# Operand slots counted from the end of each up-projection run, the last weighting moved ahead of the last sum, and uneven output pieces

## The chip, the cores and the metric

The kernel runs on one core of one Trainium2 chip. The metric is device time in microseconds (us) of one execution, the median of the runs. Five engines work side by side, each through its own list of instructions: PE multiplies matrices into eight PSUM banks, DVE (vector) and ACT (scalar) prepare operands and move results, POOL does little here, and SP issues the DMA transfers. They wait for each other by semaphores.

## The reference, cut to what matters

Two transformer blocks over 256 tokens of width 2048, float32. The change touches only the second block's feed-forward part and the final norm:

```
h2 = rmsnorm(x, ffn_norm_g)
x  = x + (silu(h2 @ w_gate) * (h2 @ w_up)) @ w_down     # width 5632
return rmsnorm(x, final_norm_g)
```

## The kernel before

**Numbers in two parts.** Each float32 operand of a product is split into a high part (rounded to the fast matmul format) and a low remainder; a product is three matmuls: high with high, high with low, low with high. ACT makes the high part of a weight tile (line 787 for a *unit* of 128x1024, line 1188 for an *op* of 128x512), DVE then makes the low part (line 1332 for a unit, line 2068 for an op). Both parts live in `w_two`, four unit slots, or the same memory as eight op slots: op slots 2u and 2u+1 are unit slot u. The loaded weights themselves lie elsewhere (`w_raw`, `cst`).

**Order of the part.** The width of 5632 is done in three parts. Each part is a *run* of up and gate projections in steps of 512 columns (3, 4 and 3 steps for runs 0, 1 and 2) and then a *down* projection of that part (`down2_0` to `down2_2`), which adds into `x`. Ahead of run 0 stands `up2_0`, the first step done in plain units.

**A step of a run** has 41 ops in a fixed list. A few K-tiles are multiplied by a seven-product scheme (Strassen's kind): three groups (*quads*) of seven ops T1, T2, T3, B11, B21, B22, T4, each one product of three matmuls, to PSUM banks 0 to 6 in this order. T1 to T4 are sums of weight blocks that DVE makes first (lines 2079, 2085, 2090, 2095: `sum_1` to `sum_4`). Between the quads stand plain gate ops, and ten plain up ops close the step; a plain op is two products, six matmuls. So a run has 123, 164 and 123 ops.

**Slots.** Op n of a run takes op slot n % 8. The first eight ops of a run find the slots taken by the last four units of the phase before: op n waits until unit n // 2 of these four is used. At the end of a run, the four first down units wait until PE has used the last op in their own two slots: `last_op(r, u)`. All of ACT's waits for it stand in order u = 0, 1, 2, 3.

**The start of a run on DVE.** `run_begin` makes the three sums and the low parts of ops 0 to 5 (and `sum_4` after op 3, B11). Only after it come the last two additions of the phase before, which free PSUM banks 2 and 3: for runs 1 and 2 the residual of the last down quarter (line 1783), for run 0 the products of `up2_0` (line 2184). DVE takes its list in order. On PE, T3 of the first quad (bank 2) waits for these two:

```
if g == 0 and st == 0 and o in (T1, T3):
    pe.wait_ge(chunk_out, C0[f"run{r}"] - (2 if o == T1 else 0) + LEAD)
```

**The end of a run.** DVE makes the low parts of down units 0 and 1, adds up the last up sums (`up_sums`, line 2117, two instructions, which need the run's last op), makes the low part of unit 2 and then the two products `mids` (line 2162). PE does down units 0 and 1, then transposes the mids (line 2278) and goes on with unit 2; units of the down projection are lines 2332 to 2334, ops are lines 2803 to 2805.

**The tail.** After the last matmul, per half of the tokens: residual (DVE, line 1783), squares with their sum (ACT, line 1040), `1/D` and epsilon (DVE, lines 2261, 2262), the product with the final gain (`weighted_row`, line 2236), square root (ACT, line 825), refinement (DVE, lines 1409 to 1412), then four pieces of 512 columns scaled in turn by DVE (line 2269) and ACT (line 1254), each stored by one DMA from SP (line 764).

Of the kernel before, what the change touches and what calls it, by code (L numbers as in the profile page):

```python
# [80 lines left out]
PLAIN = [h + k for h in (0, KT // 2) for k in range(QUADS, KT // 2)]  # L81
T1, T2, T3, B11, B21, B22, T4 = range(7)
PLAIN_GATE, PLAIN_UP = 7, 8
ITEMS = []
for _g in range(QUADS):
    ITEMS += [(_g, _o) for _o in range(7)]
    _n = len(PLAIN) // QUADS if _g < QUADS - 1 else len(PLAIN) - len(PLAIN) // QUADS * (QUADS - 1)
    _j = len(PLAIN) // QUADS * _g
    ITEMS += [(_j + _a, PLAIN_GATE) for _a in range(_n)]
ITEMS += [(_j, PLAIN_UP) for _j in range(len(PLAIN))]  # L90
OPS = len(ITEMS)
AT = {_item: _m for _m, _item in enumerate(ITEMS)}
P1_LAST, GATE_LAST, UP_FIRST = AT[QUADS - 1, B11], AT[len(PLAIN) - 1, PLAIN_GATE], AT[0, PLAIN_UP]
ROUNDS = (9, AT[QUADS - 1, T1] - 1 if QUADS > 2 else AT[QUADS - 1, T4] + 1)
BLOCKS = 2 * KT
RUNS = [(p, 1 if p == 0 else 0, k // 4) for p, (t, k) in enumerate(PARTS)]
RUN_NAMES = [f"run{p}" for p in range(len(PARTS))]
# [29 lines left out]
NTH = {1: 0, 3: 1, 4: 2}  # L127
GAIN = {1: "ffn_norm_g", 3: "attn_norm_g_2", 4: "ffn_norm_g_2"}
PIECES = [(b, q) for b in range(QB) for q in range(4)]
WIDE = 4 * P  # L130
MID0 = FT // 2
NSA_BANK = (4, 6, 2)
# [18 lines left out]
def quad_of(n):  # L151

    return n // OPS * QUADS + ITEMS[n % OPS][0]

# [127 lines left out]
def program(nc, A, cst_d, out):  # L282
# [5 lines left out]
    with ctx:  # L288
# [5 lines left out]
        def sem(name):  # L294
            if name not in sems:
                sems[name] = ctx.enter_context(nc.semaphore(name))
            return sems[name]
# [133 lines left out]
                return raw_ready[m // 2]  # L431
            return loaded[("ident", "x0", "x1", "cst", "g0", "bias_rows", "final_1")[m // 2 if m < 2 * R else m - R]]

        def op_hi(n):

            m = n % OP_SLOTS
            return w_hi[:, m // 2, m % 2 * WIDE:(m % 2 + 1) * WIDE]

        def op_lo(n):

            m = n % OP_SLOTS
            return w_lo[:, m // 2, m % 2 * WIDE:(m % 2 + 1) * WIDE]

        def raw_block(b):
# [28 lines left out]
        def last_op(r, u):  # L473

            n = OPS * (RUNS[r][2] - RUNS[r][1])
            return max(m for m in range(n) if m % OP_SLOTS // 2 == u)

        def by_token(c, b):

# [22 lines left out]
        def tiny(j):  # L502

            return small[:, 32 + 2 * j:34 + 2 * j]
# [61 lines left out]
        def _(sp):  # L566
# [194 lines left out]

            for j, (b, q) in enumerate(PIECES):
                sp.wait_ge(sem("out_ready_a" if j % 2 else "out_ready_v"), j // 2 + 1)
                sp.dma_start(out[0].rearrange("(b p) d -> p b d", p=P)[:, b, q * 512:(q + 1) * 512],
                             out_tok[:, b, q * 512:(q + 1) * 512]).then_inc(sem("stored"), 16)
            sp.wait_ge(sem("stored"), 16 * len(PIECES))


# [1 line left out]
        def _(act):  # L770
# [406 lines left out]
            def op_high(r, n):  # L1177

                o = ITEMS[n % OPS][1]
                if o in (T1, T2, T3, T4):  # L1180
                    act.wait_ge(sem("op_sums"), sums_made(r, quad_of(n), o))
                else:
                    act.wait_ge(block_raw(block_of(n)), block_arrived(r, block_of(n)))
                if n >= OP_SLOTS:
                    act.wait_ge(unit_used, U0[f"run{r}"] + n - OP_SLOTS + 1 + LEAD)
                else:
                    act.wait_ge(unit_used, U0[f"run{r}"] - R + n // 2 + 1 + LEAD)
                nc.scalar.activation(op_hi(n), op_source(n), ACT.Copy).then_inc(hi_ready, 1)  # L1188

            def gate_sigmoids(gs):  # L1190

# [55 lines left out]
            for b in range(QB):  # L1247
                squares("down2_2", 3, sums5, (b,))
                tiny_root(ROOT[5] + b, tiny(0)[:, b:b + 1], tiny(1)[:, b:b + 1])
                act.wait_ge(sem("out_root"), b + 1)  # L1250
                for j, (half, q) in enumerate(PIECES):
                    if half == b and j % 2:
                        o = out_tok[:, b, q * WIDE:(q + 1) * WIDE]
                        nc.scalar.activation(o, o, ACT.Copy, scale=tiny(2)[:, b:b + 1]).then_inc(sem("out_ready_a"), 1)


# [65 lines left out]
        def _(dve):  # L1322
# [742 lines left out]
            def op_low(r, n):  # L2065

                dve.wait_ge(hi_ready, U0[f"run{r}"] + n + 1)
                v.tensor_tensor(op_lo(n), op_source(n), op_hi(n).bitcast(f32), ALU.subtract).then_inc(sem("op_low"), 1)  # L2068

            def came(r, q, c):  # L2070

# [25 lines left out]
            def op_lows(r, n0, n1):  # L2097

                for n in range(n0, n1):
                    op_low(r, n)  # L2100
                    if ITEMS[n % OPS][1] == B11:
                        sum_4(r, quad_of(n))
                    for ahead, make in ((4, sum_1), (3, sum_2), (2, sum_3)):
                        a = n + ahead
                        if a < OPS * (RUNS[r][2] - RUNS[r][1]) and ITEMS[a % OPS][1] == T1:
                            make(r, quad_of(a))

            def run_begin(r):
# [78 lines left out]
            for p, (t0, n) in enumerate(PARTS):  # L2187
# [18 lines left out]
                gs, n0 = t0 // 4 + i1 - 1, OPS * (i1 - i0)  # L2206
                lows(down, 0, 0, 2)
                up_sums(gs, r, n0 - 1)
                lo(down, 0, 2)
                mids(gs)  # L2210
                lows(down, 0, 3, 6)
                for h in range(2):
                    mid_low(gs, i1 - 1, h, 4 + h)
# [17 lines left out]
                else:  # L2231
# [21 lines left out]
                    for b in range(QB):  # L2253
                        if b == 0:
                            dve.wait_ge(sem("first_half"), 1)
                        else:
                            dve.wait_ge(unit_used, U0[down] + 4 * nu + LEAD)
                        token_residual(3, b, 2 + b)
                        dve.wait_ge(sem("token_squares"), 15 + b)
                        t0_, t1_, t2_ = (tiny(k)[:, b:b + 1] for k in range(3))  # L2260
                        link(v.tensor_reduce(t1_, sums5[:, 4 * b:4 * b + 4], X, ALU.add))
                        v.tensor_scalar(t0_, t1_, 1.0 / D, EPS, ALU.mult, ALU.add).then_inc(sem("variance"), 1)
                        link(weighted_row(3, (b,)))
                        tiny_refine(ROOT[5] + b, t0_, t1_, t2_).then_inc(sem("out_root"), 1)
                        at.wait_for(sem("out_root"), b + 1)
                        for j, (half, q) in enumerate(PIECES):
                            if half == b and j % 2 == 0:
                                o = out_tok[:, b, q * WIDE:(q + 1) * WIDE]
                                v.tensor_scalar(o, o, tiny(2)[:, b:b + 1], None, ALU.mult).then_inc(sem("out_ready_v"), 1)


# [1 line left out]
        def _(pe):  # L2273
# [523 lines left out]
                        ins = turn(banks[:, bank, t % 2 * T + b * P:t % 2 * T + (b + 1) * P], mid_tok[:, b, t * P:(t + 1) * P])  # L2797
                ins.then_inc(sem("mid_turned"), 1)

            def product(n, bank, xh, xl, first, last):  # L2800

                wh, wl = op_hi(n), op_lo(n)
                mm(banks[:, bank, :], xh, wh, start=first, stop=False)  # L2803
                mm(banks[:, bank, :], xh, wl, start=False, stop=False)  # L2804
                return mm(banks[:, bank, :], xl, wh, start=False, stop=last)  # L2805
# [10 lines left out]
            def quad(r, st, g):  # L2816

                operands = (s_tile(1, g), s_tile(2, g), s_tile(3, g), act_tile(0, g, 0), act_tile(1, g, 0), s_tile(4, g), act_tile(1, g, 1))
                for o, (xh, xl) in enumerate(operands):
                    n = OPS * st + AT[g, o]  # L2820
                    wait_low(pe, r, n)
                    if g == 0 and st == 0 and o in (T1, T3):
                        pe.wait_ge(chunk_out, C0[f"run{r}"] - (2 if o == T1 else 0) + LEAD)
                    if g == 0 and st and o in (T1, B21, B22):
                        pe.wait_ge(chunk_out, C0[f"run{r}"] + 12 * (st - 1) + {T1: 4, B21: 6, B22: 9}[o] + LEAD)
                    product(n, o, xh, xl, g == 0, o in (T1, T2, T3, B11) and g == QUADS - 1).then_inc(unit_used, 1)

            def plain(r, st, half, j):

                n, kt = OPS * st + AT[j, (PLAIN_GATE, PLAIN_UP)[half]], PLAIN[j]  # L2830
                wait_low(pe, r, n)
                for b, bank in enumerate((B21, T4) if half == 0 else (B22, 7)):
                    ins = product(n, bank, *act_tile(0, kt, b), half == 1 and b == 1 and j == 0, j == len(PLAIN) - 1)
                ins.then_inc(unit_used, 1)

            free("up2_0", 0, -2)
# [71 lines left out]
```

## Time and profile before

| | |
|---|---|
| median of 3 runs | 2786.49 us (2785.87 to 2786.66) |
| the profiled execution | 2785.91 us, its span 2784.0 us |
| PE busy | 2766.4 us of the span, 99% |
| DVE busy | 2131.8 us, 77% |
| ACT busy | 1449.8 us, 52% |
| granted PE clock, mean | 0.999 of full |

The span runs from the first to the last instruction. A busy PE counts from the start of a matmul to its modelled end. Matmuls overlap, so a row's 0.39 us is no cost: what counts is the distance of starts.

### The profile page before, as it was taken

The page shows a single profiled execution, that of the slowest core. Times are in us where ns is not written, and L with a number is a line of the kernel's source. Part 1 is how long each engine was busy: PE and PEld are TensorE (multiplying, and loading weights), DVE is VectorE, ACT ScalarE, POOL GpSimd, SP SyncE. Part 2 cuts the span into 40 slices and gives each one's busy share as a digit, 9 for nine tenths or more (in the row PEclk, how much of TensorE's full clock was granted, in tenths as well). Part 3 has the DMA queues.
Part 4 walks back from the last instruction along what each step waited for, and adds up shares of the span by engine and source line. Part 5 has one row for each costly group of instructions (what it writes and reads, how often), then busy time and mean ns, then how long its engine had stood idle before and what let it go on. Part 6 is the DMA issues. An engine that isn't in the chain of part 4 may idle for free.

```text
span 2784.0 us, 44657 instructions
## 1 busy us (share of the span) xinstructions
PE 2766.4 (99%) x15177; PEld 2365.6 (85%) x15177; DVE 2131.8 (77%) x3428; ACT 1449.8 (52%) x2124; POOL 187.7 (7%) x96
## 2 busy tenths in 40 slices
PE   9999999999999999999999999999999999999998
PEld 7888888888888888888888888888888888888887
DVE  6988787866885787788866777777669958985985
ACT  5437765544554455665644545554456545653654
POOL 6860010000000000000000000000010000000000
PEclk9999999999999999999999999999999999999999
DMA  8975365655665665655555565655666666656655
GB/s 232 258 182 137 92 187 177 196 203 188 189 192 193 187 190 190 184 156 155 155 187 176 173 188 166 180 174 188 187 194 203 192 193 201 202 182 207 190 179 165
DMA packets 510464, 512.88 MB, mean 184 GB/s; under 512 B 90014, under 2 KB 410366, under 8 KB 509822
## 3 DMA queue, kind: packets, MB, share of 16 engines
q1 hardware_dynamic: 510254, 511.19, 61.2%
q8 instruction: 75, 1.23, 0.2%
q14 instruction: 55, 0.45, 0.0%
q10 hardware_dynamic: 80, 0.01, 0.0%
HBM read 505.83 MB, written 5.24 MB: 184 GB/s over the span
## 4 chain that ended last, share of the span: by engine, by line
PE 97%; DVE 2%; ACT 1%; issue 0%; DMA 0%; ACTq 0%; SPq 0%; DVEq 0%
PE banks L2302 33%; PE banks L2305 17%; PE banks L2332 7%; PE banks L2334 7%; PE banks L2333 7%; PE banks L2803 5%; PE banks L2805 5%; PE banks L2804 5%; PE banks L2317 3%; PE banks L2278 2%; PE banks L2319 1%; PE banks L2286 1%; PE banks L2573 1%; PE banks L2287 1%; PE banks L2288 1%; PE banks L2699 0%
## 5 line engine op out<-in xcount | busy, mean ns | idle before, releaser
L787 ACT ACTIVATE w_two<-w_raw 128x1024 fp32r<-128x1024 f32 (+1 forms) x784 | 824.7, 1059 | 889.2 <-PE banks L2305 505.4
L1332 DVE TENSOR_TENSOR w_two<-w_raw,w_two 128x1024 fp32r<-128x1024 f32 x721 | 881.9, 1234 | 441.5 <-ACT w_two L787 435.1
L2302 PE MATMUL banks<-hp,w_two 128*128 128x512 f32 x3200 | 1012.4, 397 | 1.0 <-issue 1.0
L2305 PEld LDWEIGHTS banks<-hp,w_two 128*128 128x128 f32 x3200 | 601.2, 188 | 140.6
L2305 PE MATMUL banks<-hp,w_two 128*128 128x256 f32 x3200 | 631.8, 278 | 0.0
L2302 PEld LDWEIGHTS banks<-hp,w_two 128*128 128x128 f32 x3200 | 489.3, 189 | 8.0 <-issue 4.2
L1348 DVE TENSOR_REDUCE arena<-banks 128x256 f32<-128x512 f32 x304 | 195.2, 685 | 54.1 <-PE banks L2305 48.5
L2302 PE MATMUL banks<-yp,w_two 128*128 128x512 f32 x640 | 201.6, 396 | 0.0
L2805 PE MATMUL banks<-w_two,yp 128*128 128x512 f32 x490 | 190.9, 390 | 0.0
L2803 PE MATMUL banks<-w_two,yp 128*128 128x512 f32 x490 | 190.9, 390 | 0.0
L2804 PE MATMUL banks<-w_two,yp 128*128 128x512 f32 x490 | 190.8, 389 | 0.0
L2332 PE MATMUL banks<-w_two,hp 128*128 128x512 f32 x480 | 187.5, 391 | 2.3 <-DVE w_two L1332 2.3
L2334 PE MATMUL banks<-w_two,hp 128*128 128x512 f32 x480 | 186.8, 389 | 0.0
L2333 PE MATMUL banks<-w_two,hp 128*128 128x512 f32 x480 | 186.8, 389 | 0.0
L1188 ACT ACTIVATE w_two<-w_raw 128x512 fp32r<-128x512 f32 x230 | 137.0, 626 | 71.6 <-PE banks L2805 46.3
L2332 PE MATMUL banks<-w_two,yp 128*128 128x512 f32 x416 | 162.2, 390 | 0.0
L2334 PE MATMUL banks<-w_two,yp 128*128 128x512 f32 x416 | 161.9, 389 | 0.0
L2333 PE MATMUL banks<-w_two,yp 128*128 128x512 f32 x416 | 161.9, 389 | 0.0
L2068 DVE TENSOR_TENSOR w_two<-w_raw,w_two 128x512 fp32r<-128x512 f32 x230 | 151.7, 686 | 8.6 <-ACT w_two L1188 8.5
L1268 POOL TENSOR_TENSOR w_two<-w_raw,w_two 128x1024 fp32r<-128x1024 f32 x63 | 151.3, 2410 | 62.2 <-ACT w_two L787 62.2
L2305 PEld LDWEIGHTS banks<-yp,w_two 128*128 128x128 f32 x640 | 120.2, 188 | 28.4
L2305 PE MATMUL banks<-yp,w_two 128*128 128x256 f32 x640 | 125.8, 278 | 0.0
(351 smaller groups left out, 3702.2 us busy)
## 6 DMA issues: line engine op xcount, KB each, us to landing
w_raw<-in_w_in SPq DMA_DIRECT2D x480, 256.0 KB, 3.1
w_raw<-in_w_up SPq DMA_DIRECT2D x352, 256.0 KB, 3.0
w_raw<-in_w_down SPq DMA_DIRECT2D x176, 256.0 KB, 3.0
w_raw<-in_w_ffn_down SPq DMA_DIRECT2D x176, 256.0 KB, 3.6
w_raw<-in_w_ffn_gate SPq DMA_DIRECT2D x136, 256.0 KB, 3.4
w_raw<-in_w_out SPq DMA_DIRECT2D x128, 256.0 KB, 3.6
w_raw<-in_w_ffn_up SPq DMA_DIRECT2D x126, 256.0 KB, 3.1
w_raw<-in_w_mla_proj SPq DMA_DIRECT2D x64, 256.0 KB, 3.0
```

The lines of the kernel that those rows point to most:

```text
L787: nc.scalar.activation(w_hi[:, s, 0:n], w_raw[:, s, 0:n], ACT.Copy).then_inc(hi_ready, 1)
L1332: v.tensor_tensor(w_lo[:, s, 0:n], w_raw[:, s, 0:n], w_hi[:, s, 0:n].bitcast(f32), ALU.subtract)\
L1348: v.tensor_reduce(dst, pair(b)[0:rows], X, ALU.add).then_inc(chunk_out, 1)
L2068: v.tensor_tensor(op_lo(n), op_source(n), op_hi(n).bitcast(f32), ALU.subtract).then_inc(sem("op_low"), 1)
L2302: mm(banks[:, b, :], w_hi[:, s, at:at + P], rhs[:, k0 + k, :], start=k0 + k == kt_first, stop=False)
L2305: ins = mm(banks[:, b, 0:T], w_lo[:, s, at:at + P], rhs[:, k0 + k, 0:T], start=False, stop=k0 + k == kt_last)
L2332: mm(banks[:, b0 + b, :], xh, w_hi[:, s, at], start=kt == 0, stop=False)
L2333: mm(banks[:, b0 + b, :], xh, w_lo[:, s, at], start=False, stop=False)
L2334: ins = mm(banks[:, b0 + b, :], xl, w_hi[:, s, at], start=False, stop=kt == kt_last)
L2803: mm(banks[:, bank, :], xh, wh, start=first, stop=False)
L2804: mm(banks[:, bank, :], xh, wl, start=False, stop=False)
L2805: return mm(banks[:, bank, :], xl, wh, start=False, stop=last)
```

## The change

It does five things.

1. Op n of a run takes slot (n + 6 - N) % 8, N being the ops of the run, so that the last ops lie in slots ..., 4, 5. Before the change, slot n % 8. With N = 123 this is n + 3, with N = 164 n + 2 (mod 8). The first ops of a run wait for the units whose slots they now take.
2. At the end of a run `mids` stands ahead of the low part of down unit 2.
3. In the tail the product with the gain stands ahead of the sum of squares.
4. The output pieces are 608, 416, 608 and 416 columns; DVE scales the 608s, ACT the 416s.
5. A constant GATES_AHEAD = 0 and what hangs on it; `ROUNDS` by a search. With zero, the list of ops, `ROUNDS` = (9, 19) and the start flags of PSUM come out as before.

```diff
-ITEMS = []
+GATES_AHEAD = 0
+ITEMS = [(_j, PLAIN_GATE) for _j in range(GATES_AHEAD)]
...
-ROUNDS = (9, AT[QUADS - 1, T1] - 1 if QUADS > 2 else AT[QUADS - 1, T4] + 1)
+ROUNDS = tuple(next(_m for _m in range(_a, OPS) if ITEMS[_m][1] >= PLAIN_GATE) for _a in (9, 19))
...
+PIECE = ((0, 608), (608, 1024), (1024, 1632), (1632, 2048))
...
-        def op_hi(n):
+        def op_slot(r, n):
+            return (n + OP_SLOTS - 2 - OPS * (RUNS[r][2] - RUNS[r][1])) % OP_SLOTS
 
-            m = n % OP_SLOTS
+        def op_hi(r, n):
+            m = op_slot(r, n)
...
-            return max(m for m in range(n) if m % OP_SLOTS // 2 == u)
+            return max(m for m in range(n) if op_slot(r, m) // 2 == u)
...
-                    act.wait_ge(unit_used, U0[f"run{r}"] - R + n // 2 + 1 + LEAD)
-                nc.scalar.activation(op_hi(n), op_source(n), ACT.Copy).then_inc(hi_ready, 1)
+                    act.wait_ge(unit_used, U0[f"run{r}"] - R + op_slot(r, n) // 2 + 1 + LEAD)
+                nc.scalar.activation(op_hi(r, n), op_source(n), ACT.Copy).then_inc(hi_ready, 1)
...
                 up_sums(gs, r, n0 - 1)
+                mids(gs)
                 lo(down, 0, 2)
-                mids(gs)
...
                         token_residual(3, b, 2 + b)
+                        t0_, t1_, t2_ = (tiny(k)[:, b:b + 1] for k in range(3))
+                        link(weighted_row(3, (b,)))
                         dve.wait_ge(sem("token_squares"), 15 + b)
-                        t0_, t1_, t2_ = (tiny(k)[:, b:b + 1] for k in range(3))
                         link(v.tensor_reduce(t1_, sums5[:, 4 * b:4 * b + 4], X, ALU.add))
                         v.tensor_scalar(t0_, t1_, 1.0 / D, EPS, ALU.mult, ALU.add).then_inc(sem("variance"), 1)
-                        link(weighted_row(3, (b,)))
                         tiny_refine(ROOT[5] + b, t0_, t1_, t2_).then_inc(sem("out_root"), 1)
...
-                                o = out_tok[:, b, q * WIDE:(q + 1) * WIDE]
+                                o = out_tok[:, b, slice(*PIECE[q])]
```

By the new formula the units (of the last four of the phase before) for which ops 0 to 7 wait, and the op whose use frees down units 0 to 3, are:

| run | ops 0 to 7 wait for unit, before | after | down units 0 to 3 freed by op, before | after |
|---|---|---|---|---|
| 0 and 2 (123 ops) | 0 0 1 1 2 2 3 3 | 1 2 2 3 3 0 0 1 | 121, 122, 117, 119 | 118, 120, 122, 116 |
| 1 (164 ops) | 0 0 1 1 2 2 3 3 | 1 1 2 2 3 3 0 0 | 161, 163, 157, 159 | 159, 161, 163, 157 |

## Rows read from the trace of the kernel before

**Rows 1.** The page, its part 1: busy us, share, instructions of each engine.

```profile
PE 2766.4 (99%) x15177; PEld 2365.6 (85%) x15177; DVE 2131.8 (77%) x3428; ACT 1449.8 (52%) x2124; POOL 187.7 (7%) x96
```

**Rows 2.** PE's waits, whole span: us in total, times, longest.

```profile
PE banks L2332 <- DVE w_two L1332: 2.3, 2, 1.1
```

**Rows 3.** Timeline, run 0 into down2_0: start, duration, engine, line, idle before in brackets.

```profile
2230.21 1.06 ACT L787 ACTIVATE w_two<-w_raw 128x1024 fp32r<-128x1024 f32 x1 [8.44 <-PE banks L2805]
...
2230.92 0.39 PE L2804 MATMUL banks<-w_two,yp 128*128 128x512 f32 x1
2231.15 0.39 PE L2805 MATMUL banks<-w_two,yp 128*128 128x512 f32 x1
...
2232.68 0.47 PE L2332 MATMUL banks<-w_two,hp 128*128 128x512 f32 x1 [1.14 <-DVE w_two L1332]
```

**Rows 4.** Timeline of PE in down2_1, at the transposes of the mids.

```profile
2496.24 0.39 PE L2334 MATMUL banks<-w_two,hp 128*128 128x512 f32 x1
2497.18 1.09 PE L2278 MATMUL banks<-cst,arena 128*128 128x128 f32 x8 [0.55 <-DVE arena L2162]
```

**Rows 5.** Timeline of PE at the start of run 2: T2's last matmul, T3's first.

```profile
2580.92 0.39 PE L2805 MATMUL banks<-w_two,arena_r 128*128 128x512 f32 x1
2581.39 0.47 PE L2803 MATMUL banks<-w_two,arena_r 128*128 128x512 f32 x1
```

**Rows 6.** Timeline of ACT, then DVE, around the start of run 2.

```profile
2577.29 0.63 ACT L1188 ACTIVATE w_two<-w_raw 128x512 fp32r<-128x512 f32 x1 [1.57 <-PE banks L2334]
...
2580.01 0.63 ACT L1188 ACTIVATE w_two<-arena 128x512 fp32r<-128x512 f32 x1 [1.57 <-PE banks L2334]
...
2577.96 0.69 DVE L2068 TENSOR_TENSOR w_two<-w_raw,w_two 128x512 fp32r<-128x512 f32 x1 [0.82 <-ACT w_two L1188]
2578.57 0.69 DVE L2068 TENSOR_TENSOR w_two<-cst,w_two 128x512 fp32r<-128x512 f32 x1
2579.95 1.29 DVE L1783 TENSOR_TENSOR x<-banks,x 128x512 f32<-128x512 f32 x2 [0.70 <-PE banks L2334]
```

**Rows 7.** Timeline at the start of run 0.

```profile
2103.01 1.41 DVE L2184 SCALAR_TENSOR_TENSOR arena<-banks,small,arena 128x512 f32<-128x512 f32 x2
...
2103.07 0.63 ACT L1188 ACTIVATE w_two<-arena 128x512 fp32r<-128x512 f32 x1 [1.56 <-PE banks L2334]
...
2104.57 0.47 PE L2803 MATMUL banks<-w_two,arena_r 128*128 128x512 f32 x1 [0.20 <-DVE arena L2184]
```

**Rows 8.** Timeline at the start of run 1.

```profile
2320.91 1.29 DVE L1783 TENSOR_TENSOR x<-banks,x 128x512 f32<-128x512 f32 x2 [0.70 <-PE banks L2334]
...
2321.24 0.63 ACT L1188 ACTIVATE w_two<-arena 128x512 fp32r<-128x512 f32 x1 [1.84 <-PE banks L2334]
...
2322.34 0.47 PE L2803 MATMUL banks<-w_two,arena_r 128*128 128x512 f32 x1
```

**Rows 9.** Timeline of the tail, second half of the tokens: DVE, ACT, SP, PE.

```profile
2776.79 0.68 DVE L2236 TENSOR_TENSOR arena<-x,arena 128x512 f32<-128x512 f32 x1
2777.51 0.16 DVE L1409 RECIPROCAL small<-small 128x1 f32<-128x1 f32 x1
...
2778.28 0.88 DVE L2269 TENSOR_SCALAR arena<-arena,small 128x512 f32<-128x512 f32 x2
...
2776.91 0.20 ACT L825 ACTIVATE small<-small 128x1 f32<-128x1 f32 x1 [0.41 <-DVE small L2262]
2778.28 1.33 ACT L1254 ACTIVATE arena<-arena,small 128x512 f32<-128x512 f32 x2 [1.17 <-DVE small L1412]
...
2778.80 0.33 SPq L764 DMA_DIRECT2D out<-arena  x1
...
2774.62 0.39 PE L2334 MATMUL banks<-w_two,hp 128*128 128x512 f32 x1
```

**Rows 10.** Windows after the last matmul: length, PE busy, granted clock, DMA share, GB/s.

```profile
2779.00:2779.50 0.50, 0.00 (x0) 1.00 0.00 0
2779.50:2780.00 0.50, 0.00 (x0) 0.53 0.76 279
```

More of the change, by code:

```diff
@@ L83 @@
 PLAIN_GATE, PLAIN_UP = 7, 8
-ITEMS = []
+GATES_AHEAD = 0
+ITEMS = [(_j, PLAIN_GATE) for _j in range(GATES_AHEAD)]
 for _g in range(QUADS):
     ITEMS += [(_g, _o) for _o in range(7)]
-    _n = len(PLAIN) // QUADS if _g < QUADS - 1 else len(PLAIN) - len(PLAIN) // QUADS * (QUADS - 1)
-    _j = len(PLAIN) // QUADS * _g
+    _n = (len(PLAIN) - GATES_AHEAD + QUADS - 1 - _g) // QUADS if GATES_AHEAD else len(PLAIN) // QUADS + (_g == QUADS - 1) * (len(PLAIN) % QUADS)
+    _j = sum(_o == PLAIN_GATE for _, _o in ITEMS)
     ITEMS += [(_j + _a, PLAIN_GATE) for _a in range(_n)]
@@ L432, in block_raw, with op_lo @@
             return loaded[("ident", "x0", "x1", "cst", "g0", "bias_rows", "final_1")[m // 2 if m < 2 * R else m - R]]
-        def op_hi(n):
-            m = n % OP_SLOTS
+        def op_slot(r, n):
+            return (n + OP_SLOTS - 2 - OPS * (RUNS[r][2] - RUNS[r][1])) % OP_SLOTS
+        def op_hi(r, n):
+            m = op_slot(r, n)
             return w_hi[:, m // 2, m % 2 * WIDE:(m % 2 + 1) * WIDE]
-        def op_lo(n):
-            m = n % OP_SLOTS
+        def op_lo(r, n):
+            m = op_slot(r, n)
             return w_lo[:, m // 2, m % 2 * WIDE:(m % 2 + 1) * WIDE]
@@ L763, in _ @@
                 sp.wait_ge(sem("out_ready_a" if j % 2 else "out_ready_v"), j // 2 + 1)
-                sp.dma_start(out[0].rearrange("(b p) d -> p b d", p=P)[:, b, q * 512:(q + 1) * 512],
-                             out_tok[:, b, q * 512:(q + 1) * 512]).then_inc(sem("stored"), 16)
+                sp.dma_start(out[0].rearrange("(b p) d -> p b d", p=P)[:, b, slice(*PIECE[q])],
+                             out_tok[:, b, slice(*PIECE[q])]).then_inc(sem("stored"), 16)
             sp.wait_ge(sem("stored"), 16 * len(PIECES))
@@ L2067, in op_low @@
                 dve.wait_ge(hi_ready, U0[f"run{r}"] + n + 1)
-                v.tensor_tensor(op_lo(n), op_source(n), op_hi(n).bitcast(f32), ALU.subtract).then_inc(sem("op_low"), 1)
+                v.tensor_tensor(op_lo(r, n), op_source(n), op_hi(r, n).bitcast(f32), ALU.subtract).then_inc(sem("op_low"), 1)
             def came(r, q, c):
@@ L2104, in op_lows @@
                         a = n + ahead
-                        if a < OPS * (RUNS[r][2] - RUNS[r][1]) and ITEMS[a % OPS][1] == T1:
+                        if a < OPS * (RUNS[r][2] - RUNS[r][1]) and ITEMS[a % OPS][1] == T1 and quad_of(a):
                             make(r, quad_of(a))
@@ L2267, in _ @@
                             if half == b and j % 2 == 0:
-                                o = out_tok[:, b, q * WIDE:(q + 1) * WIDE]
+                                o = out_tok[:, b, slice(*PIECE[q])]
                                 v.tensor_scalar(o, o, tiny(2)[:, b:b + 1], None, ALU.mult).then_inc(sem("out_ready_v"), 1)
@@ L2798, in mid_turn, with product @@
                 ins.then_inc(sem("mid_turned"), 1)
-            def product(n, bank, xh, xl, first, last):
-                wh, wl = op_hi(n), op_lo(n)
+            def product(r, n, bank, xh, xl, first, last):
+                wh, wl = op_hi(r, n), op_lo(r, n)
                 mm(banks[:, bank, :], xh, wh, start=first, stop=False)
@@ L2823, in quad @@
                         pe.wait_ge(chunk_out, C0[f"run{r}"] - (2 if o == T1 else 0) + LEAD)
-                    if g == 0 and st and o in (T1, B21, B22):
+                    if g == 0 and st and o in (T1, B21, B22) and not (GATES_AHEAD and o == B21):
                         pe.wait_ge(chunk_out, C0[f"run{r}"] + 12 * (st - 1) + {T1: 4, B21: 6, B22: 9}[o] + LEAD)
-                    product(n, o, xh, xl, g == 0, o in (T1, T2, T3, B11) and g == QUADS - 1).then_inc(unit_used, 1)
+                    product(r, n, o, xh, xl, g == 0 and not (GATES_AHEAD and o in (B21, T4)), o in (T1, T2, T3, B11) and g == QUADS - 1).then_inc(unit_used, 1)
             def plain(r, st, half, j):
@@ L2831, in plain @@
                 wait_low(pe, r, n)
+                if GATES_AHEAD and half == 0 and j == 0 and st:
+                    pe.wait_ge(chunk_out, C0[f"run{r}"] + 12 * (st - 1) + 6 + LEAD)
                 for b, bank in enumerate((B21, T4) if half == 0 else (B22, 7)):
-                    ins = product(n, bank, *act_tile(0, kt, b), half == 1 and b == 1 and j == 0, j == len(PLAIN) - 1)
+                    ins = product(r, n, bank, *act_tile(0, kt, b), j == 0 and (b == 1 if half else GATES_AHEAD > 0), j == len(PLAIN) - 1)
                 ins.then_inc(unit_used, 1)
```

## The prediction

> **What bounds the kernel now.** I read the page's busy times first. PE is busy 2766.4 us of a span of 2784.0 us, DVE 77% and ACT 52% [rows 1]. So time can come or go in two places only: where PE stands still in the middle, and in the tail after the last matmul. The view of PE's waits lists little in the second half: two waits of line 2332 on DVE's line 1332, 2.3 us together [rows 2]. I then read the timeline at each border that the change touches: three ends of runs, three starts of runs, the tail. The reader is to see that PE arrives at all six borders with less than 1.5 us in hand or in debt. Matmuls of 512 columns start 0.23 us apart [rows 3], so a plain op takes 6 x 0.23 = 1.38 us, an op of a quad 0.69 us, a unit of the down projection 12 x 0.23 = 2.76 us.
>
> **Ends of the runs: what is won.** At the end of run 0 the first down unit has to wait for op 121, the last but one. ACT starts on it at 2230.21 and PE starts the unit at 2232.68: 2.47 us for both conversions and their signals. PE could have started at 2231.15 + 0.23 = 2231.38 [rows 3]. The hole is 1.30 us, and the first matmul after a hole is 0.47 long instead of 0.39, which adds 0.08: 1.38 us. Run 2 has the same form and the same wait (two of them, 2.3 us) [rows 2]: 2 x 1.38 = 2.76 us.
>
> After the change unit 0 waits for op 118 (N - 5), four plain ops or 5.5 us ahead of the run's end; 2.5 us of conversion fit. Unit 1 waits for N - 3, 2.8 us ahead of the end, and is needed 2.8 us after it. Unit 2 is now the late one: released only with the run's last op. It is needed after units 0 and 1 (5.5 us) and the transposes; with 2.5 us for itself and 1.4 us for `mids` in front of it on DVE it is ready about 4 us after the end. Unit 3 follows it 1.2 us later and is needed 2.8 us later. So both holes go to zero and nothing takes their place; the cover is the 5.5 us of units 0 and 1.
>
> In run 1 (164 ops) unit 0 is freed in time already, and the hole lies at the transposes: they could start at 2496.24 + 0.23 = 2496.47 and start at 2497.18, waiting for `mids` on DVE [rows 4]: 0.71 us. After the change the low parts of units 0 and 1 are made before the run's end, then come the two `up_sums` and at once `mids`. At about 0.7 us each (like the two instructions of line 2184 [rows 7]) they end 3 us after the run's end; PE comes there 5.5 us after it. The hole goes. Sum of the ends: 2.76 + 0.71 = **3.5 us won**. Bounds: 0, if something unseen takes the place, and 3.5.
>
> **Starts of the runs: what is paid.** Shifting the slots moves the first ops too. Before, ops 0 to 5, all that `run_begin` converts, need the first three of the last four units; after it, op 3 (runs 0 and 2) or op 4 (run 1) needs the slot of the very last unit, so it can't be converted before PE has ended the phase. Queued behind on DVE is what PE waits for: the two additions that free banks 2 and 3. T3 starts 0.15 us after they end in each run: 2581.39 after 2579.95 + 1.29 [rows 5, 6], 2104.57 after 2103.01 + 1.41 [rows 7], 2322.34 after 2320.91 + 1.29 [rows 8]. There is no slack: T1 and T2 give PE 1.4 us, and the additions take just over that. Each us by which they are late is a us of the end.
>
> Run 2: the release by the last unit shows before the change as op 6's conversion, ACT at 2580.01; this is now op 3's. ACT takes 0.63, DVE follows 0.04 after ACT (2577.96 after 2577.29 + 0.63), and then starts one instruction each 0.61 us (2578.57 - 2577.96) [rows 6]. So op 3's low part starts at 2580.01 + 0.63 + 0.04 = 2580.68, then `sum_4`, ops 4 and 5 follow, and the additions start at 2580.68 + 4 x 0.61 = 2583.12 instead of 2579.95 [rows 6]: 3.17 us late. T3 comes at 2584.56.
> Run 0, the same slots: ACT at 2103.07, so the additions start at 2103.07 + 0.67 + 2.44 = 2106.18 instead of 2103.01 [rows 7]: 3.17 us.
> Run 1: only ops 4 and 5 remain behind the end (`sum_4` is done by then). ACT at 2321.24, additions at 2321.24 + 0.67 + 2 x 0.61 = 2323.13 instead of 2320.91 [rows 8]: 2.22 us.
> Sum of the starts: **8.6 us paid**. What follows T3 keeps its distance to it, for DVE takes op 6 after the additions as before. SP's queue waits on the same low parts: each refill of a weight block is issued after one of them, the first after op 3's, now at 2580.68 + 0.69 = 2581.37, 3.2 us ahead of T3. That block is read for op 17, whose slot is free only after op 9, five ops of a quad and three plain ones or 7.6 us after T3 starts, so it costs nothing. Bounds: at most 8.6, as the instructions are counted one by one; at least 6.8, if each border handed over one conversion (0.61) sooner than I count. A bound of 0 would need DVE to pass over a waiting instruction, and that is a rival below.
>
> **Tail.** Before, the weighting stands between the variance and the refinement. The root on ACT ends at 2776.91 + 0.20 = 2777.11, but DVE starts refining at 2777.51, after the weighting of 0.68 us. Ahead of the sum, the weighting runs beside ACT's squares, and refining can start at about 2777.17: 0.34 us won. The four stores go out one behind the other from 2778.80; the first waits for DVE's first piece. 608 columns instead of 512 make a DVE piece (0.88 / 2) longer by 0.08 us, and 416 make an ACT piece (1.33 / 2) shorter by 0.11 [rows 9]. As SP's chain begins with DVE's piece, the split costs 0.08 and returns about as much on a smaller last transfer. I take **0.3 us won**, between 0 and 0.6.
>
> The constant GATES_AHEAD and the new `ROUNDS` give the same list and the same numbers; they cost nothing because no instruction changes.
>
> **Sum.** 8.6 - 3.5 - 0.3 = 4.8 us more. The profiled execution took 2785.91 us (span 2784.0 and 1.9 around it): 2790.7. The median of the runs, 2786.49, lies 0.6 above it, which would give 2791.3. I take 2791.0, 0.16% above the median. A difference of 0.2%, 5.6 us, is about what measurement can tell from none; the line lies at 2792.1.
>
> **The clock, weighed.** A PE that stands still long enough loses its clock. The last matmul ends at 2774.62 + 0.39 = 2775.01 [rows 9]; the granted clock is still full up to 2779.5 and then falls, 0.53 over the next half us [rows 10]: 4.5 us later. My hole at run 2 lasts 3.25 us, from the modelled end of T2 (2580.92 + 0.39 [rows 5]) to T3 at 2584.56; that at run 0 lasts the 0.20 us that it has now [rows 7] and 3.17 more. Both are shorter. By this row the clock holds.
> The Trainium skill (TensorE: Matmul & The Clock Gate, section "Why this matters for your kernels") asks for no idle gaps between bursts of matmuls, or the half rate returns; taken strictly, both holes would be followed by slow matmuls, and the time would be that of the first rival.
>
> **Rivals.**
> *The clock falls (0.16).* The place is T3 and what follows it in runs 0 and 2. One fall seen in this trace is thin evidence, and such holes don't exist before. As an estimate, if the low level (half of 2.4 GHz, 1.2) stays as long as it took to come, 4.5 us, each fall costs half of that, 2.2 us: 2793.2 with one, 2795.4 with two. It decides from 1.1 us on: then the kernel is slower by over 0.2%.
> *The ends give nothing (0.10).* Something else, unit 2's conversion or a load, takes the place of the holes: 2791.0 + 3.5 = 2794.5. For it: unit 2 is now last. Against: more than 1 us of cover for each unit by the above.
> *The change does only good (0.07).* The additions at the starts aren't held up, and only the gains stay: 2785.9 - 3.8 = 2782.1, or 2782.7 by the median; 0.14% faster, within the line too. For it: DVE idles 0.70 us ahead of the additions now [rows 6, 8]. Against: they stand behind the waiting conversions in DVE's one list.
> *My forecast (0.67):* 2791.0, by the bounds of its terms 2785.9 + 6.8 - 3.5 - 0.6 = 2788.6 to 2791.3 + 0.3 = 2791.6.
>
> **Numbers.** The range 2788.2 to 2794.8, the lower bound less half the 0.8 us between the runs at one end, holds the forecast, one fall of the clock and the ends without gain; it leaves out two falls and the last rival. Slower by over 0.2%: 0.16 + 0.10 and a small part of the forecast's upper edge, 0.31. Faster by over 0.2% is reached by no case; 0.02 for what I haven't seen. Within 0.2%: 0.67.
>
> **What would show it.** Right: in PE's waits the two on line 1332 and the one at the transposes are gone, and new ones stand at line 2803 behind lines 2184 and 1783, near 3.4, 2.3 and 3.2 us; on DVE the additions come after ops 3 to 5 at each start; the first store goes out about 0.3 us sooner after the last matmul. Wrong: T3 still follows T1 and T2 with a hole of a few tenths; or matmuls after T3 start more than 0.23 us apart; or a new wait at lines 2332 or 2278.

## The result, and the profile after

The changed kernel takes 2792.95 us (median of 11 runs, 2791.50 to 2795.83); the kernel before took 2786.14 us on the same chip (11 runs, 2785.68 to 2786.68). The ratio is 1.0026, with a 95% interval of 1.0018 to 1.0034: slower, by an amount whose interval lies across the 0.2% line. The forecast was 2791.0. The profiled execution of the changed kernel took 2792.95 us, its span 2791.2 us: 7.0 us and 7.2 us more than before.

In the tables of the profile, lines of the changed kernel stand 6 higher than before: an op's matmuls are lines 2809 to 2811 (2803 to 2805 before), a down unit's 2338 to 2340, the additions that free banks 2 and 3 are lines 1789 and 2190 (1783 and 2184 before).

First the page, part 1, to be held against [rows 1], and the view of PE's waits, against [rows 2]:

```profile
PE 2769.3 (99%) x15177; PEld 2368.4 (85%) x15177; DVE 2130.0 (76%) x3428; ACT 1449.9 (52%) x2124; POOL 187.5 (7%) x96
```

```profile
PE banks L2809 <- DVE x L1789: 5.2, 2, 3.2
PE banks L2809 <- DVE arena L2190: 3.3, 1, 3.3
```

The two waits at a down unit on the low part (line 1332 before) are gone. In their place stand three waits at T3 on the additions, 8.5 us together. PE's busy time is up by 2.9 us for the same 15177 matmuls: some of them take longer, which no list of waits shows. The timeline of PE at the start of run 2, from T1 on, tells both apart; it answers to [rows 5].

```profile
2583.95 0.40 PE L2809 MATMUL banks<-w_two,arena_r 128*128 128x512 f32 x1
...
2585.12 0.39 PE L2811 MATMUL banks<-w_two,arena_r 128*128 128x512 f32 x1
2588.72 0.47 PE L2809 MATMUL banks<-w_two,arena_r 128*128 128x512 f32 x1 [3.21 <-DVE x L1789]
2589.02 0.39 PE L2810 MATMUL banks<-w_two,arena_r 128*128 128x512 f32 x1
2589.25 0.40 PE L2811 MATMUL banks<-w_two,arena_r 128*128 128x512 f32 x1
2589.49 0.58 PE L2809 MATMUL banks<-w_two,yp 128*128 128x512 f32 x1
2589.86 0.63 PE L2810 MATMUL banks<-w_two,yp 128*128 128x512 f32 x1
2590.29 0.63 PE L2811 MATMUL banks<-w_two,yp 128*128 128x512 f32 x1
...
2592.43 0.63 PE L2810 MATMUL banks<-w_two,arena_r 128*128 128x512 f32 x1
2592.85 0.44 PE L2811 MATMUL banks<-w_two,arena_r 128*128 128x512 f32 x1
2593.13 0.39 PE L2809 MATMUL banks<-w_two,yp 128*128 128x512 f32 x1
```

T3 now starts 4.77 us after T1, where it started 1.64 us after it. And then, four starts later, the matmuls from 2589.86 to 2592.85 stand 0.43 us apart instead of 0.23, and in run 0 those from 2108.29 to 2111.69. The nine steps from 2589.49 to 2593.13 take 3.64 us where at 0.23 they would take 2.07: 1.57 us lost, and run 0 loses the same. The reader should see that this loss is bracketed by no wait at all. The windows say what it is (length, busy time of PE, PEld, DVE, ACT and POOL, granted clock, DMA share, GB/s); the first three are run 0, the fourth run 1, the last three run 2:

```profile
2103.00:2107.00 4.00, 1.18 (x6) 0.61 (x4) 3.46 (x6) 3.68 (x7) 0.00 (x0) 1.00 0.42 126
2108.20:2111.20 3.00, 3.00 (x9) 2.34 (x8) 3.00 (x6) 1.31 (x3) 0.00 (x0) 0.51 0.65 207
2112.00:2115.00 3.00, 3.00 (x15) 2.47 (x14) 3.00 (x6) 1.90 (x3) 0.00 (x0) 1.00 0.53 162
2325.50:2329.50 4.00, 2.11 (x9) 1.78 (x10) 4.00 (x7) 2.45 (x5) 0.00 (x0) 1.00 0.57 197
2585.50:2589.00 3.50, 0.29 (x2) 0.30 (x2) 3.50 (x7) 2.57 (x5) 0.00 (x0) 1.00 0.59 164
2589.60:2592.60 3.00, 3.00 (x9) 2.33 (x8) 3.00 (x6) 1.57 (x3) 0.00 (x0) 0.50 0.61 200
2593.50:2597.00 3.50, 3.50 (x17) 2.86 (x16) 3.50 (x6) 1.97 (x4) 0.00 (x0) 1.00 0.57 158
```

In runs 0 and 2 the granted clock is at its lower level (0.50 of 2.4 GHz, so 1.2 GHz) right behind the hole, and back at 1.00 after it; in run 1, behind a shorter hole, it stays at 1.00. During the holes the table still shows 1.00: the fall comes after PE has started again.

The timeline of ACT, then DVE, at the start of run 2 shows why the additions are late; it answers to [rows 6]:

```profile
2584.21 0.63 ACT L1194 ACTIVATE w_two<-cst 128x512 fp32r<-128x512 f32 x1 [1.57 <-PE banks L2340]
...
2584.88 0.69 DVE L2074 TENSOR_TENSOR w_two<-cst,w_two 128x512 fp32r<-128x512 f32 x1 [1.42 <-ACT w_two L1194]
2585.49 0.68 DVE L2101 TENSOR_TENSOR arena<-w_raw,arena 128x512 f32<-128x512 f32 x1
2586.09 0.69 DVE L2074 TENSOR_TENSOR w_two<-w_raw,w_two 128x512 fp32r<-128x512 f32 x1
2586.69 0.68 DVE L2074 TENSOR_TENSOR w_two<-cst,w_two 128x512 fp32r<-128x512 f32 x1
2587.29 1.28 DVE L1789 TENSOR_TENSOR x<-banks,x 128x512 f32<-128x512 f32 x2
```

ACT gets op 3's slot 0.26 us after T1 has started, that is, when the last unit is done. DVE has stood for 1.42 us with the two additions behind that conversion in its list, and does op 3, `sum_4`, op 4 and op 5 before it comes to them. The start of run 1 has the same picture with two instructions less (T3 waits 2.00 us).

At the ends of the runs nothing waits any more. The timeline of PE at the end of run 0 (two rows, op then unit, against [rows 3]) and at the transposes of `down2_1` (two rows, against [rows 4]):

```profile
2235.65 0.39 PE L2811 MATMUL banks<-w_two,yp 128*128 128x512 f32 x1
2235.88 0.39 PE L2338 MATMUL banks<-w_two,hp 128*128 128x512 f32 x1
...
2501.22 0.39 PE L2340 MATMUL banks<-w_two,hp 128*128 128x512 f32 x1
2501.45 0.82 PE L2284 MATMUL banks<-cst,arena 128*128 128x128 f32 x6
```

And the tail (PE, DVE, ACT; against [rows 9]): the weighting of 0.69 us lies beside ACT's squares now (both start at 2783.29), and refining starts 0.04 us after the root ends.

```profile
2782.14 0.39 PE L2340 MATMUL banks<-w_two,hp 128*128 128x512 f32 x1
...
2783.29 0.69 DVE L2242 TENSOR_TENSOR arena<-x,arena 128x512 f32<-128x512 f32 x1
...
2784.49 0.20 ACT L831 ACTIVATE small<-small 128x1 f32<-128x1 f32 x1 [0.48 <-DVE small L2269]
2784.73 0.16 DVE L1415 RECIPROCAL small<-small 128x1 f32<-128x1 f32 x1 [0.27 <-ACT small L831]
```

The account, from the starts of the named matmuls in the two profiled executions:

| place | before | after | cost |
|---|---|---|---|
| T1 to T3, run 0 | 1.75 us | 4.89 us | +3.14 |
| T1 to T3, run 1 | 1.63 | 3.56 | +1.93 |
| T1 to T3, run 2 | 1.64 | 4.77 | +3.13 |
| slow matmuls behind T3, runs 0 and 2 | 0 | 2 x 1.57 | +3.1 |
| three ends of runs | 3.6 of holes | 0 | -3.6 |
| last matmul to the end of the span | 9.41 | 9.02 | -0.4 |
| sum | | | +7.3 |

The profiled executions differ by 7.04 us; most of the rest is the time up to run 0, whose T1 starts 0.20 us earlier (2102.62 for 2102.82).

### The profile page after: what moved, and what is told of

Its sections match the earlier page's. It is cut to its first block, busy times and chain, and to the rows that moved or that the text cites. A ratio compares the mean times of both kernels' runs of the same rounds, so it can differ in the third digit from the quotient of the medians.

```text
span 2791.2 us, 44657 instructions
## 1 busy us (share of the span) xinstructions
PE 2769.3 (99%) x15177; PEld 2368.4 (85%) x15177; DVE 2130.0 (76%) x3428; ACT 1449.9 (52%) x2124; POOL 187.5 (7%) x96
## 4 chain that ended last, share of the span: by engine, by line
PE 98%; DVE 1%; ACT 0%; DMA 0%; issue 0%; ACTq 0%; SPq 0%; DVEq 0%
PE banks L2308 33%; PE banks L2311 16%; PE banks L2340 7%; PE banks L2339 7%; PE banks L2338 7%; PE banks L2809 5%; PE banks L2810 5%; PE banks L2811 5%; PE banks L2323 3%; PE banks L2284 2%; PE banks L2325 1%; PE banks L2292 1%; PE banks L2579 1%; PE banks L2293 1%; PE banks L2294 1%; PE banks L2705 0%
```

## The experiments

The theory after the result: the new slots alone make the three holes at T3 (distances over 0.23 us from T2's last matmul), because the two additions stand behind conversions that now wait for the last unit; and the long holes of runs 0 and 2 cost a second time, because the clock falls behind them. Rivals: (a) the order of `mids`, or some transfer, has a share in it; (b) the slow matmuls have to do with what runs beside them, not with the hole; (c) what was gained at the ends can't be had without the loss at the starts. The kernel before ran beside the experiments, at 2785.98 us on the chip of e1 to e4 and 2785.96 us on that of e5 to e8.

**e1_slots_only: the kernel before with the slots alone**

```diff
+        def op_slot(r, n):
...
+            return (n + OP_SLOTS - 2 - OPS * (RUNS[r][2] - RUNS[r][1])) % OP_SLOTS
...
-            m = n % OP_SLOTS
+            m = op_slot(r, n)
...
-            return max(m for m in range(n) if m % OP_SLOTS // 2 == u)
+            return max(m for m in range(n) if op_slot(r, m) // 2 == u)
...
-                    act.wait_ge(unit_used, U0[f"run{r}"] - R + n // 2 + 1 + LEAD)
+                    act.wait_ge(unit_used, U0[f"run{r}"] - R + op_slot(r, n) // 2 + 1 + LEAD)
```

> The kernel before with the new slots and nothing else of the change. My theory (the slots hold up the two bank-freeing additions at each start, and PE's clock falls after the holes of runs 0 and 2): ends -3.5, starts +8.2, clock +3.1, so 7.8 us above before, about 2794.0; in PE's waits the three at line 2803's T3, near 3.3, 2.0 and 3.2 us. Rival (the cost comes from the new order at the run's end or from the tail, not from the slots): 2782 to 2786, no wait above 0.3 us at T3.

Measured: 2793.97 us (six runs, 2791.95 to 2796.99), ratio 1.0029 [1.0016, 1.0041]. Its view of PE's waits repeats that of the changed kernel (lines 2 lower):

```profile
PE banks L2807 <- DVE x L1787: 5.2, 2, 3.2
PE banks L2807 <- DVE arena L2188: 3.3, 1, 3.3
```

Behind both long holes the granted clock falls again; this is run 0, from 2110.00 to 2112.00:

```profile
2110.00:2112.00 2.00, 2.00 (x7) 1.51 (x6) 2.00 (x5) 1.26 (x2) 0.00 (x0) 0.50 0.62 153
```

All three holes at the ends are gone as well, that at the transposes included, without the new order of `mids`. So the slots are the whole change in the middle of the kernel, its gain and its loss. Of rival (a) the order of `mids` falls here. No transfer shows a share either: T3 starts 0.15 us after the additions end, in the changed kernel's run 2 (2588.72 after 2587.29 + 1.28) as before the change, and e2 has no long hole with the same slots.

**e2_additions_first: the changed kernel, with the two additions ahead of the conversions that wait**

```diff
+            AHEAD = (3, 4, 3)
...
-                op_lows(r, 0, 6)
+                op_lows(r, 0, AHEAD[r])
+            def run_go_on(r):
...
+                op_lows(r, AHEAD[r], 6)
...
+            run_go_on(0)
...
+                        if c == 3:
+                            run_go_on(r + 1)
```

Both calls stand right behind the two additions.

> The changed kernel with the two additions moved ahead of the first conversion that waits for the last unit (op 3 in runs 0 and 2, op 4 in run 1). My theory: T3 follows T1 and T2 with a hole of 0.2 to 0.3 us again and the clock stays, the ends keep their 3.5 and the tail its 0.3; but ops 3 to 5 are now behind the additions, so up to 0.5 us at the fifth op of runs 0 and 2: 2782.5 to 2784.5. Rival (the first ops' operands themselves are late, and the additions don't matter): holes of over 1.5 us stay at T3 or just behind it, 2788 or more.

Measured: 2783.39 us (2783.01 to 2785.84), ratio 0.9991 [0.9982, 1.0000]. T3 waits 0.20 us at most, as before the change [rows 7], and no matmul is slow. Two small holes appear further on, as the conversions behind the additions are ready later. The timeline of PE shows one of them at the start of run 2, at B21:

```profile
2581.17 0.40 PE L2820 MATMUL banks<-w_two,yp 128*128 128x512 f32 x1
2581.65 0.50 PE L2818 MATMUL banks<-w_two,yp 128*128 128x512 f32 x1
```

The two stand 0.48 us apart instead of 0.23, and the next step is 0.33 for 0.23: about 0.35 us lost, twice in each of runs 0 and 2, 1.4 us in all. The place of the additions in DVE's list decides the loss, as the prediction's sum had it.

**e6_additions_after_op3: the additions one conversion (and `sum_4`) further back**

```diff
-            AHEAD = (3, 4, 3)
+            AHEAD = (4, 6, 4)
```

This is the edit against e2. In run 1 it puts two conversions, of ops 4 and 5, ahead of the additions, as in the changed kernel.

> The changed kernel with the two additions moved ahead by two DVE instructions only in runs 0 and 2 (behind op 3's low part and sum_4), unmoved in run 1. My theory (each instruction ahead of them is 0.61 us of the end): holes at T3 of 2.0 us in all three runs instead of 3.3, 2.0 and 3.2, so 2.4 us less than the changed kernel without falls of the clock (2789.8): 2787.4, and 1.6 more for each fall, of which holes of 2.0 us have fewer: median 2787.4 to 2789.5. Rival (it is the wait for op 3 alone that counts, not what stands behind it): 2791 or more.

Measured: 2789.03 us (2787.83 to 2789.99), ratio 1.0010 [1.0001, 1.0019]. T3 waits 2.1, 2.0 and 2.0 us. The clock falls behind that of run 0 and not behind the other two, in the windows of the one profiled execution (run 0, run 1, run 2):

```profile
2107.80:2110.30 2.50, 2.50 (x7) 2.00 (x6) 2.50 (x5) 0.89 (x2) 0.00 (x0) 0.50 0.63 200
2325.60:2328.60 3.00, 2.13 (x9) 1.80 (x10) 3.00 (x6) 1.43 (x3) 0.00 (x0) 1.00 0.55 175
2588.00:2591.00 3.00, 3.00 (x14) 2.44 (x14) 3.00 (x6) 1.27 (x2) 0.00 (x0) 1.00 0.65 183
```

The time goes with the number of instructions that stand between the wait and the additions: 2783.39 us with none (e2), 2789.03 with two in each run (e6), 2792.95 with four in runs 0 and 2 and two in run 1. The falls of the clock are in these times.

**e3_awake: the changed kernel, with PE kept at work in the holes of runs 0 and 2**

```diff
+                    if g == 0 and st == 0 and o == T2 and r != 1:
+                        for _ in range(4):
+                            product(r, n, 7, xh, xl, True, True)
                     product(r, n, o, xh, xl, g == 0, ...)
```

> The changed kernel with T2's product of the first quad done four times more into a bank that is free then (12 matmuls, 2.8 us, in runs 0 and 2; their result is not used), so that PE works through most of the two long holes. My theory (the slow matmuls after T3 are PE's low clock): T3 starts when it does now, but no matmul after it is slow: 3.1 us less than the changed kernel, 2789.8, and its runs lie within about 1 us instead of 4. Rival (they are slow because DVE and ACT read and write the same memory just then, or as operands are late): the 12 matmuls after T3 stay 0.43 us apart, 2793.

Measured: 2791.66 us (2790.13 to 2792.48), ratio 1.0019 [1.0010, 1.0028]; expected was 2789.8, and a spread of about 1 us where it is 2.4. T3 comes no sooner. With 12 matmuls in the place of most of the hole, 0.7 us and 0.6 us of it are left, and no matmul behind it is slow in either run. But in this profiled execution the clock falls in run 1, which the edit doesn't touch, behind a hole of the same size as in the changed kernel, where it held. The timeline of PE and the window there:

```profile
2325.78 0.47 PE L2809 MATMUL banks<-w_two,arena_r 128*128 128x512 f32 x1 [2.01 <-DVE x L1789]
...
2327.01 0.60 PE L2811 MATMUL banks<-w_two,yp 128*128 128x512 f32 x1
2327.41 0.63 PE L2809 MATMUL banks<-w_two,yp 128*128 128x512 f32 x1
...
2329.97 0.62 PE L2809 MATMUL banks<-w_two,yp 128*128 128x512 f32 x1
```

```profile
2327.20:2330.20 3.00, 3.00 (x8) 2.35 (x8) 3.00 (x6) 1.56 (x3) 0.00 (x0) 0.50 0.49 119
```

The miss of 1.9 us is near the price of one fall, 1.6 us, that I hadn't expected. Only the profiled execution shows it; the mean granted clock of the runs fits it, 0.999 in the two shortest (2790.13 and 2790.38) and 0.998 in the other nine. At the same distance behind T3 DMA moved as much in run 1 of the changed kernel (117 GB/s from 2328.80 to 2331.80, for 119 here), where the clock held; so load from transfers doesn't explain it.

**e5_awake_all: the same in all three runs**

```diff
-                    if g == 0 and st == 0 and o == T2 and r != 1:
-                        for _ in range(4):
+                    if g == 0 and st == 0 and o == T2:
+                        for _ in range((4, 2, 4)[r]):
```

> As e3, with T2's product of the first quad done twice more in run 1 too (6 matmuls, 1.4 us of its 2.2 us hole). In e3's profile the clock was kept in runs 0 and 2 and fell in run 1, after a hole of 2.0 us after which the changed kernel's profile had kept it. My theory, widened (a hole of 2 to 3.3 us makes the clock fall in some executions and not in others, 1.6 us each time): no fall at all, all runs at 2789.5 to 2790.6, the 2789.8 that e3 was to give. Rival (e3's rest comes from its added matmuls, or from something else at run 1): 2791 to 2793 as e3.

Measured: 2790.30 us (2789.62 to 2791.64), ratio 1.0016 [1.0007, 1.0025]. No slow matmul follows a T3, and holes of 0.8 us or less are left. T3 is as late as in the changed kernel, and 2.7 us are back. Five of its eleven runs lie above what I expected, and the profiled one (2791.33) is one of these. It was late before anything that the edit touches: T1 of run 0 starts at 2104.13, for 2102.62 in the changed kernel. The timelines of PE at the kernel's own start, of this kernel and then of the changed one, show 1.0 us of that at the first plain product, 0.9 of it lost since the first transposes:

```profile
6.46 5.71 PE L2284 MATMUL banks<-cst,arena 128*128 128x128 f32 x32
...
18.52 0.70 PE L2308 MATMUL banks<-hp,w_two 128*128 128x512 f32 x2 [0.96 <-issue]
```

```profile
6.31 1.97 PE L2284 MATMUL banks<-cst,arena 128*128 128x128 f32 x16 [0.24 <-DMA arena<-in_x]
8.87 1.97 PE L2284 MATMUL banks<-cst,arena 128*128 128x128 f32 x16 [0.60 <-DMA arena<-in_x]
...
17.50 0.70 PE L2308 MATMUL banks<-hp,w_two 128*128 128x512 f32 x2 [0.95 <-issue]
```

The 32 transposes show where it went: in e5 the first 20 start 0.21 us apart, up to 10.6, and the rest 0.11, while in the changed kernel they start 0.11 apart within each sixteen. So PE worked at half its pace for longer at the start of this execution. That this was the lower clock is likely but not shown: the record of the granted clock begins where the pace doubles, at 10.6 us here and at 5.6 us in the changed kernel, and at full. The other 0.5 us of T1's lateness is lost before 102 us and was not followed further. For the question it is enough that rival (b) falls: the same work beside the same transfers, with PE busy in the hole, keeps the clock.

**e4_slot_jump: the old slots at a run's start, the new ones from op 31 on**

```diff
-            return (n + OP_SLOTS - 2 - OPS * (RUNS[r][2] - RUNS[r][1])) % OP_SLOTS
+            return (n if n < JUMP else n + OP_SLOTS - 2 - OPS * (RUNS[r][2] - RUNS[r][1])) % OP_SLOTS
...
+        JUMP = UP_FIRST
...
-                    act.wait_ge(unit_used, U0[f"run{r}"] + n - OP_SLOTS + 1 + LEAD)
+                    act.wait_ge(unit_used, U0[f"run{r}"] + slot_before(r, n) + 1 + LEAD)
```

`UP_FIRST` is op 31, the first plain up op of a run's first step; `slot_before` is the last earlier op in the same slot.

> The changed kernel, but the slots are those of before up to the first plain up op of a run's first step, and the new ones from there on; each op waits for the op that had its slot before it. My theory: starts as in the kernel before (holes of 0.2 to 0.4 us at T3, no fall of the clock), ends and tail as in the changed one: 2786.1 - 3.5 - 0.3 = 2782.3; the jump takes some ops' lead over PE from 8 to 5 ops once in a run, which the 1.38 us of a plain op cover. Rival (the jump stalls ACT and DVE): a new PE wait of 1 to 3 us in each run, 2785 to 2791.

Measured: 2781.88 us (2781.58 to 2783.13), ratio 0.9986 [0.9977, 0.9995]: faster than both kernels. The timeline of PE at the start of run 2, T2's last matmul and T3's first:

```profile
2578.50 0.39 PE L2817 MATMUL banks<-w_two,arena_r 128*128 128x512 f32 x1
2578.96 0.47 PE L2815 MATMUL banks<-w_two,arena_r 128*128 128x512 f32 x1
```

They are 0.46 us apart, for 0.47 before the change [rows 5]; no matmul is slow, and the ends have no holes. The time fits the sum of the gains: 2785.98 - 3.6 - 0.4 = 2782.0. So rival (c) falls too: the gain at the ends and the loss at the starts hang on different ops of the same rule.

**e7_mids_only: the kernel before with `mids` ahead of unit 2's low part**

```diff
-                lo(down, 0, 2)
                 mids(gs)
+                lo(down, 0, 2)
```

> The kernel before with only mids moved ahead of down unit 2's low part. My theory: only run 1's hole at the transposes goes, 0.7 us: 2785.4; the two waits on line 1332 stay. Rival (mids pays with unit 2's conversion): a new wait at unit 2, no gain or a loss, 2786 or more.

Measured: 2785.24 us (2784.76 to 2786.09), ratio 0.9997 [0.9988, 1.0006], 0.7 us below the kernel before. The interval holds 1, so the times alone don't show this gain; the timeline does. The timeline of PE at the transposes of `down2_1`, against [rows 4], and the wait that stays:

```profile
2496.30 0.39 PE L2334 MATMUL banks<-w_two,hp 128*128 128x512 f32 x1
2496.53 1.03 PE L2278 MATMUL banks<-cst,arena 128*128 128x128 f32 x8
```

```profile
PE banks L2332 <- DVE w_two L1332: 2.3, 2, 1.1
```

On its own this edit removes the hole at the transposes, 0.7 us, which e1's slots remove without it. The two don't add.

A window of this kernel's tail bears on the clock, to be held against [rows 10]. The last matmul ends at 2774.32, and by 2776.50 the clock is down:

```profile
2776.50:2777.00 0.50, 0.00 (x0) 0.00 (x0) 0.44 (x2) 0.00 (x0) 0.00 (x0) 0.50 0.28 94
```

**e8_pieces_only: the kernel before with pieces of 608 and 416**

```diff
+PIECE = ((0, 608), (608, 1024), (1024, 1632), (1632, 2048))
...
-                                o = out_tok[:, b, q * WIDE:(q + 1) * WIDE]
+                                o = out_tok[:, b, slice(*PIECE[q])]
```

> The kernel before with only the output pieces of 608 and 416 columns. My theory: from the start of the last matmul to the end of the span as before (9.4 us) within 0.1 us, for DVE's piece, the first in SP's chain, comes 0.08 later and the last transfer is smaller. Rival (ACT's pieces set the end, and a shorter one brings it forward): 0.2 us or more less.

Measured, one execution: 2785.53 us; from the last matmul (2774.43) to the end of the span (2783.75) 9.32 us, for 9.41 before. The tail repeats well from trace to trace: 9.39 to 9.42 us in the three without an edit of it (before, e1, e7), 9.01 to 9.04 in the six with both edits. So the pieces bring about 0.1 us of the tail's 0.4, which leaves 0.3 to the weighting. No run has the weighting by itself, but the timelines show its share: from the last matmul to the first piece 3.37 us in the changed kernel (2782.14 to 2785.51), for 3.66 before [rows 9] and in e8. Both gains are smaller than the spread of the runs.

## Where the prediction was right and where it was wrong, step by step

- **Failed: "The clock, weighed", its sentence "By this row the clock holds".** The sum put the clock at nothing. The clock fell behind the holes of runs 0 and 2, at T3, the place that the first rival named, and the prediction's own sign of being wrong, matmuls after T3 more than 0.23 us apart, is there. It cost 1.57 us each, 3.1 us in all, where the rival's estimate was 2.2 each: the low stretch holds 8 matmuls at 0.43 us. The step read the 4.5 us between the last matmul and the fall of the clock in the tail [rows 10] as the time that a hole must last. But the fall in the middle showed only after PE had started again, and it came behind waits of 3.2 and 3.3 us, and in e3 and e6 behind waits of 2.0 and 2.1 us. Nor is the 4.5 us a steady delay. In the ten traces the clock falls between 2.1 us (e1, e2, e7) and 5.0 us (the changed kernel) after the end of the last matmul. The window of e7 above shows one. So one execution's delay in the tail was no lower bound for a hole. The Trainium skill (TensorE: Matmul & The Clock Gate, section "Why this matters for your kernels") asks for no idle gaps above a certain length between bursts of matmuls, or the half rate returns. The changed kernel's trace agrees behind its waits of 3.3 and 3.2 us, and its wait of 2.0 us, where the clock held, doesn't speak against it; the falls in e3 and e6 show that a gap of 2.0 us can cost the clock too.
- **Starts of the runs: right in mechanism, a little too large.** Forecast 8.6 us, measured 8.2; T3 waits 3.3, 2.0 and 3.2 us where 3.4, 2.3 and 3.2 stood in the forecast. Runs 0 and 2 came to 3.14 and 3.13 (forecast 3.17). Run 1's term was mis-sized: 1.93 instead of 2.22. I had taken its release from an ACT row 0.53 us after T1 [rows 8]; after the change ACT starts 0.26 us after T1 in all three runs, as it did in runs 0 and 2 before, so that row must have waited for something later than the unit. e2 shows that the position of the additions is the cause.
- **Ends of the runs: right.** Forecast 3.5 us won, measured 3.6; unit 2, the new late one, makes nobody wait. e1 corrects one thing: the 0.7 us at the transposes come from the slots already, while the order of `mids` earns the same 0.7 us only without them (e7).
- **Tail: right within its bounds.** Forecast 0.3, measured 0.4: the weighting brought 0.29 for 0.34, and the pieces 0.1 (e8) where the forecast had about nothing.
- **The sum.** 2790.7 from the profiled execution, plus 3.1 for the clock, less 0.4, 0.1 and 0.1 for the three terms, is 2793.2; 2792.95 was measured. Without the falls the three terms give 2790.1, 0.9 us under the forecast of 2791.0, which had been raised from 2790.7 towards the median of the runs. e5 stands at 2790.3 with the starts as late and no fall seen.
- **The rivals.** "The clock falls" is what happened, with two falls and at 2793.2 by the measured price; "The ends give nothing" and "The change does only good" are refuted by the timelines. That the time lies within the range given is luck: by the prediction's own price two falls lay outside it, at 2795.4, and they came within because a fall was cheaper than estimated and the starts a little cheaper too. The likeliest case, with no fall, was the wrong one.

The spread of the runs may be falls as well. The mean granted clock of a run orders the times of the changed kernel without exception: 0.999 in the three shortest (2791.50 to 2792.40), 0.998 in the next five (2792.93 to 2793.96), 0.997 in the three longest (2794.23 to 2795.83). A varying number of falls would do that, as one fall's 1.57 us is 0.0006 of the time. But the mean is no count of falls: it also holds the low stretch after the last matmul, which costs nothing, and one fall showed as 0.998 in e3's trace and as 0.999 in e6's. Falls aren't the whole spread either: e2, with no long hole, spreads over 2.8 us, and three falls would give 2794.5 (2792.95 less two and plus three), which leaves 1.3 us of the longest run unexplained; a late start like that of e5 is of that size. Only one execution of each kernel has a trace, so how many falls each run had is argued, not shown.

What stays open: what decides, behind a hole of 2 us, whether the clock falls. The same hole in run 1 (a wait of 2.0 us) was followed by a fall in e3, and by none in the changed kernel, in e1 and in e6.

## What to carry to other kernels

When buffers are handed out by a rotating rule, look at both ends of the rotation: shifting it so that the last users free the right slots also makes the first users wait for other ones, and on an engine with one list in order everything behind such a waiting conversion waits too. Here a rule that differs at the start and at the end (e4) kept the gain and lost nothing, 11 us better than the uniform shift. And price a new hole in the matmuls twice, by its length and by a possible fall of the clock behind it; the delay after the last matmul of a kernel, 2.1 to 5.0 us in these traces, doesn't say how short a hole may be.

## What the runs showed of the hardware

- Behind every wait of 3.2 us or more seen at T3 (two each in the changed kernel and e1) the granted clock went to 0.50 for about 8 matmuls, 0.43 us apart instead of 0.23: 1.6 us each.
- Between the end of the last matmul and the fall of the granted clock lay 2.1 us in three of ten traces (e1, e2, e7), 2.4 to 3.5 in three (e4, e8, e3) and 4.5 to 5.0 in four (before, e6, e5, the changed kernel).
- Behind waits of 2.0 to 2.1 us it fell in two of six cases seen in traces (e3 run 1, e6 run 0; not in e6's runs 1 and 2, nor in run 1 of the changed kernel and of e1). Behind holes of 0.8 us or less at the same places (e2, e4, e5) it didn't fall.
- The fall shows some matmuls after PE has started again, not in the hole: 4 matmuls start ahead of the first slow step in run 2 of the changed kernel, and 6 in e3's run 1. A list of waits therefore shows the hole and misses the second loss; the distance of starts and the granted clock of a window show it.
